# State update between the residual passes of two chunks, and constant products in TensorE's waits ahead of the first gather

## The chip, the cores and the metric

The kernel runs on one core of one Trainium2 chip. The metric is the device time of one execution in microseconds (us). TensorE multiplies, VectorE and ScalarE work on rows and on what TensorE leaves in PSUM, GpSimd (POOL) issues the gathers and scatters, SyncE (SP) issues the loads and stores.

## The reference, cut to what matters

One decoder layer for a prompt of 1024 tokens and 8 sample tokens: a norm, a projection `z = h @ W_in`, a matrix memory (mLSTM) of 4 heads in chunks of 128 tokens beside a causal convolution, an output projection with a residual, a second norm, and a mixture of 32 experts of which each token takes two.

```python
# one chunk of the mLSTM: output, then the state for the next chunk
num = einsum(s, v) + a_inter * (q @ C);  h = num / max(|den|, exp(-m))
C_new = decay * C + einsum(wl, k, v)
# behind the chunk
x  = x + g1 * (concat(hm, hc) @ w_out)
h2 = rms_norm(x) * (1 + sc2) + sh2
x  = x + g2 * hier_moe(h2)     # router logits, top-1 group, top-2 experts, 32 experts
```

## The kernel before

The work has three parts: projections and convolution (to about 380 us), the chunks (to about 610 us), and the experts and the final norm (to the end). Each engine has its own instruction list, written out by hand in program order; semaphores tie the lists together. There is no planner: what stands ahead of an instruction on its engine runs ahead of it.

**The chunks.** The prompt has 8 chunks c of 128 tokens, and each chunk gives one tile of output rows. TensorE (`pe_rest`, loop at L1166 and on) runs, for chunk c: `inputs(c)`, with the decay matrices (L1000, L1003), the transposes of the tile `h2` of chunk c-3 (L1085, `h2_transpose`), the scores (L1011) and the transposes of V and K (L1020, L1023); then `out_conv(c-1)`, `heads_turned(c-1)` (L1051), the router `slot` (L1100, ranks at L1106, L1108, lists at L1119), `out_heads(c-1)` (both halves of the output products are L1059), `from_state(c)` (L1030), `state(c)` (L1038, which gives `kv_ps`) and `numerator(c)` (L1044). `h2_transpose(i)` waits for `h2` of tile i, for the ScalarE copy of the tile before, and for the state `caug` of chunk i+2, since it writes the banks from which VectorE reads the state products. The transposes of V write a bank that the `h2T` copy reads, and wait for it.

**VectorE** runs for chunk c, in `dve_rest`: `state(c-1)` (L804: four updates of `caug`, one for each head), `numerators(c-1)` (L820), `heads(c-1)`, `scores(c)`, `head_scale`, `feats`, then `slot_read` (L733 and on), `tile_h2(c-2)` (L710, L711), `routed` (L753 to L781: one-hot rows, first maxima; about 20 short instructions) and `tile_x2(c-1)`. The last is the residual in two passes: `y = y * gate` in PSUM (L697), once the output products are done, and `x2 = x2 + y` (L699), which gives `x2_ready`. In chunk 6 the sample rows are routed too, behind the residual. `state(7)` stands behind the loop.

**ScalarE** runs for chunk c: `decay(c)` (L487), `tile_h2T(c-3)` (L461, the copy of the transposes), `values(c)`, `head_rstd(c-1)`, `from_state(c)` (L502) and `tile_stats(c-1)` (L450 to L453: the norm of x2, which waits for `x2_ready`). **SP** stores x2 and h2 of each tile (L332, L334) and loads the x rows two tiles ahead.

**Behind the last chunk** TensorE runs `out_heads(7)`, `h2_transpose(6)`, `slot(7)`, `h2_transpose(7)`, `slot(8)`, `slot(9)`, `slot(10)`, each of which waits for VectorE or ScalarE, whose lists stand in the same order. VectorE then writes the expert lists (L1522, L1523), and POOL issues the gather of expert 0's rows (L1328), which TensorE transposes (L1650).

**The experts.** SP loads the weights: those of experts 0 and 1 once the last `h2` is there, then it waits for the first two gathers (L1261), then experts 2 and 3, and each further expert when the products of the one four ahead are done (L1245 gate and up, L1252 down). ScalarE and VectorE split each weight into a high and a low part (L1394, L1400; L1512, L1517), and TensorE multiplies (L1663, L1683). Experts with over 128 rows get further turns.

Of the kernel before, what the change touches and what calls it, by code (L numbers as in the profile page):

```python
# [22 lines left out]
P = 128  # L23
# [3 lines left out]
NC_ = T // P  # L27
# [82 lines left out]
def build(nc, x_prompt, x_sample, c_prompt, c_sample, C0, n0, m0, cache, w_ada, b_ada, norm1_g, w_in,  # L110
# [12 lines left out]
    with ExitStack() as ctx:  # L123
        sems = {}

        def sem(name):
            if name not in sems:
                sems[name] = ctx.enter_context(nc.semaphore(name))
            return sems[name]

        def step(name):

            return sem("steps_" + STEP[name][0])
# [15 lines left out]
        def sb(scope, name, shape, dt=F32):  # L149
            return scope.enter_context(nc.sbuf_tensor(name, shape, dt))  # L150
# [9 lines left out]
        ps = ctx.enter_context(nc.psum_tensor("ps", [P, 8, 512], F32))  # L160
# [3 lines left out]
        ident = sb(ctx, "ident", [P, P])  # L164
        ones = sb(ctx, "ones", [P, P])
# [434 lines left out]
        def dve_rest(dve, chain):  # L600
# [80 lines left out]
            def c0_update(c):  # L681
                for b in (2 * c - 2, 2 * c - 1):
                    dve.wait_ge(sem("c0_scaled"), H * (b + 1))
                    dve.wait_ge(sem("vB_ps"), b + 1)
                    for h in range(H):
                        dve.scalar_tensor_tensor(out=c0(b, h), in0=ps[:, YB + b % 2, h * DH:(h + 1) * DH],
                                                 scalar=sm[:, 9, h * S + b:h * S + b + 1], in1=c0(b, h),
                                                 op0=ALU.mult, op1=ALU.add).then_inc(sem("cnew_ready"), 1)

            def tile_x2(i, n):  # L690

                b = i % 2
                y = ps[0:n, YB:YB + 2, :].rearrange("p b n -> p (b n)")
                dve.wait_ge(sem("y_ps"), i + 1)
                if i == 0:
                    dve.wait_ge(sem("bcv_ready"), 3)
                chain(dve.tensor_tensor(y, y, bcv[:, 0, :], ALU.mult))  # L697
                dve.wait_ge(sem(f"row_in{b}"), 16 * (i // 2 + 2))
                dve.tensor_tensor(x2[0:n, b, :], x2[0:n, b, :], y, ALU.add).then_inc(sem("x2_ready"), 1)  # L699

# [12 lines left out]
            def sample_x2():  # L713
                dve.wait_ge(sem("fold_in"), 16 * 9)
                dve.wait_ge(step("fold_y_ps"), after("fold_y_ps"))
                dve.tensor_tensor(h2f, ps[:, 0, 0:2 * P], fold_row(0), ALU.mult).then_inc(step("fold_y_read"), 1)
                dve.wait_ge(step("fold_y_read"), after("fold_y_read"))
                dve.tensor_tensor(x2f, x2f, h2f, ALU.add).then_inc(step("fold_x2"), 1)
# [64 lines left out]
            def routed(k):  # L783
                if k >= 1:
                    places(k - 1)
                route(k)

            def scores(c):
                dve.wait_ge(sem("s_ps"), c + 1)
                dve.wait_ge(sem("wx_ready"), 4 * (c + 1))  # L790
                if c:
                    dve.wait_ge(sem("num_ps"), c)
                dve.scalar_tensor_tensor(out=sT[:, :, :], in0=ps[:, 0, :].rearrange("p (h t) -> p h t", h=H), scalar=QK,
                                         in1=wx[:, :, :], op0=ALU.mult, op1=ALU.mult).then_inc(sem("sT_ready"), 1)
                dve.wait_ge(sem("k_ps"), c + 1)
                if c:
                    dve.wait_ge(sem("kv_ps"), c)
                dve.scalar_tensor_tensor(out=kw[:, :, :], in0=ps[:, 2, :].rearrange("p (h t) -> p h t", h=H), scalar=QK,
                                         in1=bc(wx[:, :, P - 1:P], DH), op0=ALU.mult, op1=ALU.mult).then_inc(sem("kw_ready"), 1)

            def state(c):
                dve.wait_ge(sem("kv_ps"), c + 1)
                for h in range(H):
                    dve.scalar_tensor_tensor(out=caug[:, h, :], in0=caug[:, h, :], scalar=dec[:, h, c:c + 1],  # L804
                                             in1=ps[:, 2 + h // 2, (h % 2) * VA:(h % 2) * VA + VA],
                                             op0=ALU.mult, op1=ALU.add).then_inc(sem("caug_ready"), 1)
# [10 lines left out]
            def numerators(c):  # L817
                dve.wait_ge(sem("num_ps"), c + 1)
                dve.wait_ge(sem("n2_ready"), 4 * (c + 1))
                dve.tensor_tensor(num[:, :, :].rearrange("p (a h) d -> p a h d", a=2),  # L820
                                  ps[:, 4:6, 0:2 * VA].rearrange("p a (h d) -> p a h d", h=2),
                                  n2s[:, :, :].rearrange("p (a h) d -> p a h d", a=2), ALU.add).then_inc(sem("num_ready"), 1)
# [36 lines left out]
            query_rows()  # L859
            heads(0)  # L860
            for c in range(1, NC_):
                if c >= 2:
                    state(c - 1)
                if 2 <= c <= 5:
                    c0_update(c - 1)
                if c >= 2:
                    numerators(c - 1)
                    if c == 4:
                        sample_x2()
                    heads(c - 1)  # L870
                scores(c)
                head_scale(c - 1)
                feats(c - 1)
                if c == 1:
                    sample_heads()
                    sample_centre()
                if c == 2:
                    sample_feats()
                if c >= 3:
                    slot_read(POS[c - 3])  # L880
                if c == 6:
                    routed(POS[c - 3])
                if c >= 2:
                    tile_h2(c - 2, P)
                if c == 6:
                    slot_read(SMP)
                    tile_x2(c - 1, P)
                    routed(SMP)
                else:
                    if c >= 3:  # L890
                        routed(POS[c - 3])
                    tile_x2(c - 1, P)
                if c == 4:
                    sample_h2()
            state(NC_ - 1)
            numerators(NC_ - 1)
            heads(NC_ - 1)
            dve.wait_ge(sem("caug_ready"), 1 + H * NC_)
# [47 lines left out]
        def pe_rest(pe):  # L946
# [87 lines left out]
            def state(c):  # L1034
                pe.wait_ge(sem("vaug_ready"), c + 1)
                pe.wait_ge(sem("kw_ready"), c + 1)
                for h in range(H):
                    mm = pe.matmul(ps[:, 2 + h // 2, (h % 2) * VA:(h % 2) * VA + VA], kw[:, h, :], vaug[:, h, :],  # L1038
                                   start=True, stop=True)
                mm.then_inc(sem("kv_ps"), 1)  # L1040
# [38 lines left out]
            def h2_transpose(i, n):  # L1079
                pe.wait_ge(sem("h2_ready"), i + 1)  # L1080
                if i:
                    pe.wait_ge(sem("h2T_ready"), i)
                pe.wait_ge(sem("caug_ready"), 1 + H * min(i + 3, NC_))
                for k in range(KD):
                    mm = pe.transpose(ps[:, 2 + k // 4, (k % 4) * P:(k % 4) * P + n], h2[0:n, :].rearrange("t (p k) -> t k p", k=KD)[:, k, :],  # L1085
                                      ident[0:n, 0:n])
                mm.then_inc(sem("h2T_ps"), 1)
# [35 lines left out]
            def slot(k):  # L1123

                if k < NT:
                    mm = router(k, rows[SEQ[k]])
                else:
                    pe.wait_ge(sem("slot_read"), k)
                if 1 <= k <= NT:
                    mm = rank(k - 1, rows[SEQ[k - 1]])  # L1130
                if k == NT:
                    mm = counts()
                if k >= 2:
                    mm = listed(k - 2, rows[SEQ[k - 2]])
                mm.then_inc(sem("lg_ps"), 1)

            def state_queries():
                pe.wait_ge(sem("c0_in"), 64)
                pe.wait_ge(step("query_ready"), after("query_ready"))
                pe.wait_ge(sem("num_ready"), 1)  # L1140
                for b in range(S):
                    for h in range(H):
                        mm = pe.matmul(ps[32 * h:32 * h + S, 5, QR], query(h, b), c0(b, h),
                                       start=(b == 0), stop=(b == S - 1), skip_group_check=True)
                mm.then_inc(step("qcr_ps"), 1)
# [81 lines left out]
            out_heads(NC_ - 1)  # L1227
            h2_transpose(NC_ - 2, P)
            slot(NT - 2)
            h2_transpose(NC_ - 1, P)  # L1230
            slot(NT - 1)
            slot(NT)
            slot(NT + 1)
            moe_pe(pe)


# [1078 lines left out]
```

## Time and profile before

| what | value |
|---|---|
| median of the runs | 1021.9 us (1021.04 to 1026.14, 3 runs) |
| profiled execution, its own time | 1022.85 us |
| its span, first to last instruction | 1021.1 us |
| busy: TensorE, weight loads, VectorE, ScalarE, POOL | 904.9, 743.5, 757.5, 499.9, 191.1 us |
| mean granted clock of TensorE | 0.943 |
| chain that ended last | PE 76%, DVE 8%, DMA 7%, ACT 4%, issue 3% |
| from 590, 600, 610 us, 10 us each: TensorE busy | 6.78, 4.35, 2.67 us |
| the same: granted clock | 0.53, 0.50, 0.50 |
| the same: busy share of the DMA engines | 0.70, 1.01, 0.25 |
| from 650 to 900 us, each 50 us: TensorE busy, DMA share | 50.00 us, 0.97 or 0.98 |

A time in the trace counts from the first instruction. The granted clock is the share of full speed: 1.00 is 2.4 GHz, 0.50 is 1.2 GHz. A busy TensorE is not TensorE at its peak, since matmuls overlap and their ends are modelled. An instruction on float32 operands appears as two in the trace: 4 products in the code are 8 rows.

### The profile page before, as it was taken

Reading aid. Unit: us, or ns where it says so; the run is one execution under the profiler, and the core shown is the slowest. Engines: PE = TensorE matmul, PEld = TensorE weight load, DVE = VectorE, ACT = ScalarE, POOL = GpSimd, SP = SyncE. Lnnn points to the kernel's source line nnn. Section 1 sums busy time; section 2 is a strip of 40 time slices with the busy share of each in tenths; the row PEclk is TensorE's granted clock in tenths of the full one; section 3 lists DMA queues with packets and bytes.
Section 4 is the critical chain, followed back from the end, with each engine's and each line's share of the span. In section 5 each row is a group of like instructions: output and inputs, shape, how many; then the busy total and the mean of one; then the engine's idle time right before and its main releaser. Section 6 shows DMA issues by size and latency. Waiting matters only on the chain.

```text
span 1021.1 us, 12971 instructions
## 1 busy us (share of the span) xinstructions
PE 904.9 (89%) x4995; PEld 743.5 (73%) x4995; DVE 757.5 (74%) x1030; ACT 499.9 (49%) x635; POOL 191.1 (19%) x152
## 2 busy tenths in 40 slices
PE   4499999989999999999998956999999999989800
PEld 2298998979999885556665555888888888878700
DVE  4541389978998565666756658899999999989567
ACT  5441221131212164324211126888888888878367
POOL 1100000000000000000000004345444433457234
PEclk9899999999999999999998956999999999999965
DMA  8962811111211072111213278999999999989374
GB/s 340 347 265 73 340 46 39 42 42 8 77 42 45 1 251 72 62 68 43 81 42 119 82 288 311 384 376 383 385 381 381 385 384 386 410 318 410 140 319 195
DMA packets 65554, 213.46 MB, mean 209 GB/s; under 512 B 14300, under 2 KB 35792, under 8 KB 47558
## 3 DMA queue, kind: packets, MB, share of 16 engines
q1 hardware_dynamic: 54550, 195.70, 50.4%
q0 software_dynamic: 10944, 16.94, 4.5%
q8 instruction: 40, 0.66, 0.3%
q14 instruction: 20, 0.16, 0.0%
HBM read 199.25 MB, written 34.64 MB: 229 GB/s over the span
## 4 chain that ended last, share of the span: by engine, by line
PE 76%; DVE 8%; DMA 7%; ACT 4%; issue 3%; SPq 1%; POOL 1%; POOLq 0%; DVEq 0%; ACTq 0%
PE ps L2222 27%; PE ps L1663 15%; PE ps L1059 11%; PE ps L1683 7%; PE ps L1650 3%; DMA wada<-in_w_ada 2%; DMA eraw<-in_w_up 2%; DMA expert_results<-ysb,scur 2%; PE ps L2189 2%; PE ps L1100 1%; SPq L1726 1%; DVE elo L1512 1%; PE ps L1219 1%; PE ps L1003 1%; DVE ps L1637 1%
## 5 line engine op out<-in xcount | busy, mean ns | idle before, releaser
L1512 DVE TENSOR_TENSOR elo<-eraw,ehi 128x2048 fp32r<-128x2048 f32 x72 | 161.4, 2283 | 0.0
L2111 DVE SCALAR_TENSOR_TENSOR z<-z,wdT 128x1024 f32<-128x1024 f32 x120 | 146.2, 1281 | 0.8
L1394 ACT ACTIVATE ehi<-eraw 128x2048 fp32r<-128x2048 f32 x72 | 134.1, 1908 | 6.0 <-DMA eraw<-in_w_gate 3.1
L2222 PE MATMUL ps<-hhi,whi 128*128 128x344 f32 x576 | 124.9, 326 | 10.5 <-ACT hhi L1951 7.6
L1929 ACT ACTIVATE z<-ps 128x1032 f32<-128x1032 f32 x24 | 24.8, 1034 | 208.2 <-PE ps L2222 208.2
L2222 PE MATMUL ps<-hhi,wlo 128*128 128x344 f32 x576 | 123.3, 323 | 0.0
L2222 PE MATMUL ps<-hlo,whi 128*128 128x344 f32 x576 | 122.4, 321 | 0.0
L1059 PE MATMUL ps<-wout,z 128*128 128x512 f32 x256 | 113.3, 595 | 1.9 <-DVE z L850 1.0
L2222 PEld LDWEIGHTS ps<-hhi,whi 128*128 128x128 f32 x576 | 97.9, 190 | 13.3 <-issue 13.2
L2222 PEld LDWEIGHTS ps<-hhi,wlo 128*128 128x128 f32 x576 | 98.7, 191 | 0.0
L2222 PEld LDWEIGHTS ps<-hlo,whi 128*128 128x128 f32 x576 | 96.8, 189 | 0.0
L2084 DVE TENSOR_TENSOR wlo<-wraw,whi 128x1024 fp32r<-128x1024 f32 x22 | 26.9, 1224 | 82.7 <-ACT whi L1923 82.7
L1059 PEld LDWEIGHTS ps<-wout,z 128*128 128x128 f32 x256 | 47.4, 190 | 56.0 <-issue 54.7
L1517 DVE TENSOR_TENSOR dlo<-draw,dhi 128x2048 fp32r<-128x2048 f32 x36 | 82.5, 2292 | 0.0
L1663 PE MATMUL ps<-ehi,xhi 128*128 128x512 f32 x288 | 79.2, 419 | 2.1 <-issue 2.1
L1325 POOL MEMSET xg<- 128x2048 f32 x1 | 1.8, 1804 | 409.5 <-DVE marks L899 409.5
L1663 PE MATMUL ps<-ehi,xlo 128*128 128x512 f32 x288 | 71.2, 389 | 0.0
L1663 PE MATMUL ps<-elo,xhi 128*128 128x512 f32 x288 | 71.1, 389 | 0.0
L1339 POOL DMA_INDIRECT expert_results<-ysb,lists x27 | 67.0, 2480 | 20.5 <-ACT ysb L1420 16.2
L1400 ACT ACTIVATE dhi<-draw 128x2048 fp32r<-128x2048 f32 x36 | 69.5, 1932 | 0.0
L1328 POOL DMA_INDIRECT xg<-h_scratch,glists x32 | 34.7, 1084 | 169.9 <-PE ps L1650 130.5
L1573 DVE TENSOR_TENSOR xlo<-ps,xhi 128x1024 fp32r<-128x1024 f32 x36 | 44.1, 1225 | 29.5 <-ACT xhi L1404 29.5
(401 smaller groups left out, 1531.0 us busy)
## 6 DMA issues: line engine op xcount, KB each, us to landing
eraw<-in_w_gate SPq DMA_DIRECT2D x36, 1024.0 KB, 13.1
eraw<-in_w_up SPq DMA_DIRECT2D x36, 1024.0 KB, 15.9
draw<-in_w_down SPq DMA_DIRECT2D x36, 1024.0 KB, 16.4
wada<-in_w_ada SPq DMA_DIRECT2D x24, 1024.0 KB, 15.1
wraw<-in_w_in SPq DMA_DIRECT2D x12, 1024.0 KB, 5.4
y<-expert_results SPq DMA_DIRECT2D x3, 2048.0 KB, 16.1
xt<-in_x_prompt SPq DMA_DIRECT2D x8, 512.0 KB, 10.8
wout<-in_w_out SPq DMA_DIRECT2D x2, 2048.0 KB, 9.7
```

Of the source, the lines that this page charges most:

```text
L1059: mm = pe.matmul(ps[0:n, bank + a, :], lhs, wout[:, k, a * 512:(a + 1) * 512], start=(k == H), stop=(k == H - 1))
L1328: pool.indirect_dma_start(out=xg[:, b, :], out_offset=None, in_=h2_dram, in_offset=bass.IndirectOffsetOnAxis(ap=at, axis=0), bounds_check= ...
L1339: pool.indirect_dma_start(out=ye_dram, in_=ysb[:, b, :], in_offset=None, out_offset=bass.IndirectOffsetOnAxis(ap=at, axis=0), bounds_check ...
L1394: act.activation(ehi[:, s % 2, i, :, :], eraw[:, s, i, :, :], ACT.Copy).then_inc(sem("ehi_ready"), 1)
L1400: act.activation(dhi[:, s % 2, :, :], draw[:, s, :, :], ACT.Copy).then_inc(sem("dhi_ready"), 1)
L1512: dve.tensor_tensor(elo[:, s, i, :, :], eraw[:, s, i, :, :], ehi[:, s % 2, i, :, :].bitcast(F32), ALU.subtract)\
L1517: dve.tensor_tensor(dlo[:, s, :, :], draw[:, s, :, :], dhi[:, s % 2, :, :].bitcast(F32), ALU.subtract)\
L1573: dve.tensor_tensor(xlo[:, b, :, :], ps[:, 0:2, :].rearrange("p a (k n) -> p (a k) n", k=4), xhi[:, b, :, :].bitcast(F32), ALU.subtract).t ...
L1663: mm = pe.matmul(ps[:, 2, :].rearrange("p (i f) -> p i f", i=2), x[:, b, k, :], w[:, :, k, :], start=(i + k == 0), stop=(i == 2 and k == K ...
L1683: mm = pe.matmul(ps[:, 4 + 2 * b + a, :], x[:, j, :], w[:, j, a * 512:(a + 1) * 512], start=(i + j == 0), stop=(i == 2 and j == 1))
L2111: dve.scalar_tensor_tensor(out=z[:, GB0 + b, PAD:SC], in0=z[:, U0 + b, w:w + T], scalar=wdT[:, b, w:w + 1], in1=z[:, GB0 + b, PAD:SC], op0 ...
L2222: mm = pe.matmul(ps[0:n, bank + c, 0:TW], w(k), h[:, k, c * TW:(c + 1) * TW], start=first, stop=last)
```

## The change

`state(6)` moves from the head of VectorE's chunk 7 to between the two passes of `tile_x2(5)`, and `state(7)` from behind the loop to between the two passes of `tile_x2(6)`. TensorE gets 11 products of the constants `ones` and `ident` into bank 0 of PSUM, which nothing reads in that stretch: two behind `slot(7)`, one behind the last transposes, four, one and three behind `slot(8)`, `slot(9)` and `slot(10)`.

```diff
-            def tile_x2(i, n):
+            def tile_x2(i, n, between=None):
...
                 chain(dve.tensor_tensor(y, y, bcv[:, 0, :], ALU.mult))
+                if between is not None:
+                    state(between)
                 dve.wait_ge(sem(f"row_in{b}"), 16 * (i // 2 + 2))
                 dve.tensor_tensor(x2[0:n, b, :], x2[0:n, b, :], y, ALU.add).then_inc(sem("x2_ready"), 1)
...
             for c in range(1, NC_):
-                if c >= 2:
+                if 2 <= c <= 6:
                     state(c - 1)
...
                 if c == 6:
                     slot_read(SMP)
-                    tile_x2(c - 1, P)
+                    tile_x2(c - 1, P, c)
                     routed(SMP)
                 else:
                     if c >= 3:
                         routed(POS[c - 3])
-                    tile_x2(c - 1, P)
+                    tile_x2(c - 1, P, c if c == 7 else None)
...
-            state(NC_ - 1)
             numerators(NC_ - 1)
...
+            def keep_clock(n):
+
+                for _ in range(n):
+                    pe.matmul(ps[:, 0, :], ones[:, :], ident[:, :].rearrange("p (o n) -> p o n", o=1).broadcast_to([P, 4, P]),
+                              start=True, stop=True)
...
             h2_transpose(NC_ - 2, P)
             slot(NT - 2)
+            keep_clock(2)
             h2_transpose(NC_ - 1, P)
+            keep_clock(1)
             slot(NT - 1)
+            keep_clock(4)
             slot(NT)
+            keep_clock(1)
             slot(NT + 1)
+            keep_clock(3)
             moe_pe(pe)
```

## Rows read from the trace of the kernel before

**Rows 1.** Timeline, 534 to 547: start us, us, engine, line, operation [idle before <-releaser].

```profile
535.11 1.06 PE L1038 MATMUL ps<-vaug,kw 128*128 128x130 f32 x8
...
536.15 1.22 DVE L699 TENSOR_TENSOR x<-x,ps 128x1024 f32<-128x1024 f32 x1
...
537.40 1.06 ACT L450 ACTIVATE z<-x 128x1024 f32<-128x1024 f32 x1 [0.94 <-DVE x L699]
...
539.02 1.12 ACT L487 ACTIVATE wx<-ps,rowsT 128x128 f32<-128x128 f32 x4
...
542.14 1.94 PE L1085 MATMUL ps<-ident,h 128*128 128x128 f32 x8 [3.78 <-DVE caug L804]
...
544.12 1.02 ACT L461 ACTIVATE h2T<-ps 128x1024 f32<-128x1024 f32 x1 [3.98 <-PE ps L1085]
...
545.59 0.93 PE L1020 MATMUL ps<-ident,z 128*128 128x128 f32 x4
```

**Rows 2.** Timeline, 564 to 569.

```profile
564.52 1.06 PE L1038 MATMUL ps<-vaug,kw 128*128 128x130 f32 x8
...
565.16 1.22 DVE L699 TENSOR_TENSOR x<-x,ps 128x1024 f32<-128x1024 f32 x1
...
566.30 1.12 DVE L804 SCALAR_TENSOR_TENSOR caug<-caug,dec,ps 128x130 f32<-128x130 f32 x4
...
567.57 1.13 PE L1085 MATMUL ps<-ident,h 128*128 128x128 f32 x8 [1.10 <-DVE caug L804]
...
568.54 7.03 PE L1059 MATMUL ps<-wout,z 128*128 128x512 f32 x16
```

**Rows 3.** Timeline, 587 to 618.

```profile
587.89 1.97 PE L1100 MATMUL ps<-wr,h2T 128*128 128x36 f32 x16 [1.11 <-ACT h2T L461]
...
590.14 0.61 PE L1119 MATMUL ps<-ohm,ohp 128*128 128x32 f32 x4
...
592.86 1.97 PE L1085 MATMUL ps<-ident,h 128*128 128x128 f32 x8 [2.11 <-DVE h L711]
...
595.95 3.63 PE L1100 MATMUL ps<-wr,h2T 128*128 128x36 f32 x16 [1.11 <-ACT h2T L461]
...
605.58 0.61 PE L1106 MATMUL ps<-emk,ustrict 128*128 128x32 f32 x2 [4.30 <-DVE emk L778]
...
607.28 1.04 PE L1119 MATMUL ps<-ohm,ohp 128*128 128x32 f32 x4
...
609.67 1.03 PE L1119 MATMUL ps<-ohm,ohp 128*128 128x32 f32 x4 [1.35 <-DVE ohp L755]
...
612.08 1.24 POOL L1328 DMA_INDIRECT xg<-h_scratch,glists  x1 [38.68 <-DVE glists L1523]
...
615.58 1.97 PE L1650 MATMUL ps<-ident,xg 128*128 128x128 f32 x8 [4.88 <-DMA xg<-h_scratch,glists]
```

**Rows 4.** Windows of 1 us: us, PE busy (instructions), granted clock, DMA share, GB/s.

```profile
512.00:513.00 1.00, 1.00 (x8) 0.56 0.00 0
...
515.00:516.00 1.00, 1.00 (x6) 0.73 0.00 0
...
590.00:591.00 1.00, 0.75 (x7) 0.81 0.59 238
...
610.00:611.00 1.00, 0.70 (x4) 0.50 0.48 197
```

**Rows 5.** Waits of SP, landings of gathers, of gate and up weights (early, late), ScalarE's waits.

```profile
SPq L1261 <- DMA xg<-h_scratch,glists: 21.4, 1, 21.4
...
DMA to landing us min/median/max: 3.5/8.4/9.6
...
DMA to landing us min/median/max: 8.2/10.9/13.4
...
DMA to landing us min/median/max: 17.5/19.3/21.3
...
ACT ehi L1394 <- DMA eraw<-in_w_up: 1.3, 2, 0.9
```

## The prediction

> **What bounds the kernel now.** I read the windows first, then the timeline of the stretch that the diff touches, then the DMA landings. In the residual passes and the routing TensorE runs nearly without a pause, and where it pauses the end of the kernel moves with it: the pauses there are the subject. The first is in front of the transposes of tile 4: they start at 542.14 after 3.78 us of waiting for `caug`, which VectorE updates only after it has routed the sample rows, and they then take 1.94 us where the same transposes of tile 5 take 1.13 us [rows 1, 2]. The second is the same wait one chunk later, 1.10 us [rows 2]. The others stand in a row behind the last residual pass: 2.11 us for the last `h2`, 1.11 us for its copy, 4.30 us for the last routing, 1.35 us for the one-hot rows, 4.88 us for the first gather [rows 3]. The clock falls to 0.50 in the microsecond from 590 and is at 0.50 still at 610 [rows 4], so the work between these waits runs at 1.2 GHz: the last full router with its ranks takes from 595.95 to 601.28 (the next row's start less its wait), 5.33 us, where the one before, mostly at 2.4 GHz, took from 587.89 to 590.75, 2.86 us [rows 3].
>
> Behind that stretch TensorE is busy without a pause for more than 250 us, but the DMA engines are as full. The landing time of the gate and up weights grows from a median of 10.9 us to 19.3 us, and late in the stage ScalarE waits 0.9 us for them [rows 5]: there the transfers set the pace. So the question for the expert stage is when its transfers start. Those of experts 0 and 1 start at the last `h2`, and end about 610.5 (share 0.48 in the window from 610) [rows 4]; those of expert 2 on wait 21.4 us for the two first gathers [rows 5], and the engines run empty in it: their share is already 0.48 in the microsecond from 610. The gather is thus the event to follow: both TensorE and the transfers hang on it.
>
> **State update, chunk 6.** Four instructions move from behind the routing of the sample rows to between the two residual passes of tile 5. Nothing is added. They cannot start before the state products end at 536.17 [rows 1], and they take 1.12 us [rows 2]: `caug` is there at 537.3 instead of just before 542.14. TensorE then goes on to the transposes as soon as it has its decay matrices, at 538.4 (542.14 less 3.78). What is late next: the second pass, which stood at 536.15, ends about 538.5 instead of 537.4, and behind it on ScalarE's queue stand the statistics (537.40), the decays (1.12 us from 539.02) and then the copy of `h2T` (1.02 us) [rows 1]. All of it comes 1.2 us later, so the copy, free of its wait for TensorE, runs from 541.3 to 542.3, and the transposes of V, which need its bank, start at 542.4 instead of 545.59 [rows 1]. Saved: 3.2 us of the 3.8 that stand in the wait. VectorE does the same work in another order, so its `heads` start at the same time. On SP's queue the store of tile 5 comes 1.2 us later, and nothing asks for it before tile 7 is loaded, two output products further on; on POOL's queue nothing stands there. VectorE's new wait, for the state products, holds up only that second pass. Bounds: 3.6 us (the wait, less the copy's remainder) if the half clock also goes away; 1.6 us if the half clock, which cost 0.81 us on the transposes, falls on two such groups of the following work.
>
> **State update, chunk 7.** The state products end at 565.58 instead of at the end of the second pass at 566.38, so the four updates start about 0.7 us earlier and the transposes at 566.9 instead of 567.57. But the output products behind the transposes wait for the second pass, which now ends at 567.9: they start at 568.0 instead of 568.54 [rows 2]. Saved: 0.5 us, between 0 and 0.7. The statistics of tile 6 move back by 1.5 us and the copy of tile 5's transposes behind them, and `heads` of chunk 7 by 0.5 us; TensorE asks for both only behind its output products, which take 7.03 us [rows 2]. Together the last `h2`, and with it the weights of experts 0 and 1, come 3.7 us earlier.
>
> **The fills.** 11 products, 22 instructions of 128x512, are added. The output products have the same shape: 16 of them take 7.03 us, 0.43 us each with the overlap taken off [rows 2]. At 2.4 GHz the fills are 1.7, 0.9, 3.4, 0.9 and 2.6 us against waits of 2.11, 1.11, 4.30, 1.35 and 4.88 us [rows 3]: each lies beside work of VectorE, ScalarE or the gather's transfer that TensorE waits for, and costs nothing; without that cover it costs its own length. If the clock stays at 2.4 GHz they save the half clock: 0.85 us on the transposes (1.97 against 1.13), 2.47 us on the last router (5.33 against 2.86), and by the same ratio 1.27 us of the 2.74 us from 605.58 to 608.32 and 0.42 us of the last 1.03 us: 5.0 us [rows 2, 3].
>
> But the clock fell about 590.6 [rows 4], and the first fill stands behind work that ends at 590.75 [rows 3]: it cannot prevent a fall at that place, only bring the clock back. The clock did come back between 515 and 516 while TensorE was busy [rows 4]. I take that case: two products at half clock are 3.4 us instead of a wait of 2.1 us, so the last transposes come 1.3 us later, and from there on the clock is full: 5.0 - 1.3 = 3.7 us. A fill that runs at full clock but covers a fall a little later loses less. At 512 to 513 the clock was falling with TensorE's busy share at 1.00, behind the short matmuls that open a chunk [rows 4]. The Trainium skill (TensorE: Matmul & The Clock Gate, "Why this matters for your kernels") advises against idle gaps between bursts as what drops the clock; by that rule alone the fills hold it throughout and the sum takes 5.0 us. The row speaks against relying on it.
>
> **The first gathers.** Their lists come 3.7 + 3.7 = 7.4 us earlier, so the first is issued at 604.7 instead of 612.08 [rows 3], while the weights of experts 0 and 1, only 3.7 us earlier, end about 606.8. For 2 us they share the engines. A gather lands after 3.5 us at the least and 8.4 us in the middle, 9.6 us at most, of those of this stage [rows 5]; bounds of the loss 0 and 6.1 us. The weights are done 2 us after the first issue, so I take 0.4 us. The Trainium skill (Trainium Kernel Development and Optimization, "Key Constraints") says that transfers of all queues run on the same 16 engines and interleave; if it held for the whole gather, rival 2 would be the result.
>
> **Sum.** 3.2 + 0.5 + 3.7 - 0.4 = 7.0 us. The profiled execution took 1022.85 us (span 1021.1, and 1.75 outside it), which gives 1015.8; the median of the runs is 1021.9, 0.95 below it, so the forecast for the median is 1014.9 us.
>
> **Rivals.** (1) The clock stays up throughout: 3.7 + 5.0 - 0.4 = 8.3 us, 1013.6. For it: the fills leave only 0.2 to 0.9 us of each wait. Against: where the clock fell. (2) The gather, now under weight traffic, lands as gathers later in the stage do, 8.4 instead of 3.5 us: 7.4 - 4.9 = 2.5 us, 1019.4. Against: the traffic ends 2 us after the issue. (3) The transfers alone set the end of the stage, and all that counts is when the first weights start: 3.7 us, 1018.2. For it: the growing landing times. Against: the engines stand idle before the gathers land, so they restart with them. (4) Slower: the clock falls and the fills never bring it back. Then they run at 3.4, 1.7, 6.9, 1.7 and 5.2 us against waits of 2.11, 1.11, 4.30, 1.35 and 4.88 us: 5.2 us too long in all, against 3.7 us saved by the state updates: 1023.4. It decides at the fill of four, if its instructions take 0.86 us each. (5) The state updates give nothing, since something else releases TensorE there, and the fills give 3.3: 1018.6.
>
> **Chances.** Forecast 0.50; rival 1, 0.25; rivals 2, 3 and 5 together 0.19; rival 4, 0.06. A measurement of this kernel can tell 0.5%, 5.1 us, from no change; the limit is 1016.8. The first two cases are faster but for the bad end of the forecast (the chunk 6 term at its low bound and a gather that takes 1 us more than said: 4.4 us), for which I take off 0.03: faster 0.72. Rivals 2, 3 and 5 lie within 0.5%, and so does most of rival 4: same 0.26. Slower 0.02, the end of rival 4 where the state updates give nothing either (5.2 us lost). The range starts 1.8 us below rival 1, for its chunk 6 term at the high bound (0.4) and the spread of the runs, at 1011.8, and reaches up to rival 3, at 1018.3.
>
> **What the profile after would show.** Chunk 6: transposes of tile 4 right behind the decay matrices, no wait for `caug`, and a wait of about 2 us of the V transposes for the `h2T` copy instead. Chunk 7: `caug` ahead of the second pass, output products 0.5 us earlier. Fills: 22 instructions, of 0.43 us or 0.86 us, and the last router at about 2.9 us instead of 5.3. Gathers: first landing within 4 us of its issue. SP's loads for expert 2 about 7 us earlier. A first gather landing later than 5 us after issue, or a wait of ScalarE for weights longer than 3 us near the end of the stage, would make the forecast wrong.

## The result, and the profile after

The kernel after takes 1020.32 us (median of 20 runs, 1016.89 to 1025.58), the kernel before 1023.00 us (20 runs, 1020.76 to 1030.27). The ratio over all the runs is 0.9962, interval 0.9945 to 0.9979: 3.9 us faster, between 2.1 and 5.6; the two medians alone lie 2.7 us apart and the two lowest runs 3.9. Nine of the 20 runs before lie at 1026.0 us or above and one after lies above 1023, a split that the last section traces to a stretch ahead of the change, so part of the difference may be chance. The forecast was 7.0 us. The direction was right and the size was not: 1020.32 lies above the whole range, and the gain is under the 5.1 us that the prediction named as its limit.

The profiled execution after took 1021.01 us (span 1019.2), that of before 1022.85 us (span 1021.1), so this pair differs by only 1.9 us. It is already 1.35 us apart at the state products of chunk 6, which start at 533.76 instead of 535.11 [rows 1], ahead of every changed instruction. So the changed part is read by intervals from that point on, not by positions.

First TensorE's timeline after, from the state products of chunk 6 to the expert rows. Columns as in [rows 1].

```profile
533.76 1.06 PE L1039 MATMUL ps<-vaug,kw 128*128 128x130 f32 x8
...
536.95 1.16 PE L1086 MATMUL ps<-ident,h 128*128 128x128 f32 x8
...
541.03 0.93 PE L1021 MATMUL ps<-ident,z 128*128 128x128 f32 x4 [2.04 <-ACT h2T L461]
...
542.61 8.03 PE L1060 MATMUL ps<-wout,z 128*128 128x512 f32 x16
...
563.79 1.13 PE L1086 MATMUL ps<-ident,h 128*128 128x128 f32 x8 [0.50 <-DVE caug L806]
564.88 7.10 PE L1060 MATMUL ps<-wout,z 128*128 128x512 f32 x16
...
575.17 8.83 PE L1060 MATMUL ps<-wout,z 128*128 128x512 f32 x16
583.84 1.05 PE L1086 MATMUL ps<-ident,h 128*128 128x128 f32 x8
...
588.70 3.48 PE L1141 MATMUL ps<-ident,ones 128*128 128x512 f32 x4
591.97 1.25 PE L1086 MATMUL ps<-ident,h 128*128 128x128 f32 x8
593.07 1.02 PE L1141 MATMUL ps<-ident,ones 128*128 128x512 f32 x2
594.34 1.98 PE L1101 MATMUL ps<-wr,h2T 128*128 128x36 f32 x16 [0.25 <-ACT h2T L461]
...
597.04 3.68 PE L1141 MATMUL ps<-ident,ones 128*128 128x512 f32 x8
...
612.33 1.59 PE L1662 MATMUL ps<-ident,xg 128*128 128x128 f32 x8 [4.38 <-DMA xg<-h_scratch,glists]
```

Three things are to be seen. The wait of 3.78 us for `caug` in front of the transposes of tile 4 is gone, and a wait of 2.04 us for the `h2T` copy stands two groups later, as foretold. The first fill takes 3.48 us for two products, 0.87 us an instruction, which is half clock, and what follows it is back at full clock. And of the three groups of output products shown, all of one shape, two are long: 8.03 and 8.83 us where [rows 2] had 7.03.

The windows after say why. Columns: stretch, its length, busy time of TensorE (instructions), of its weight loads, VectorE, ScalarE and POOL, granted clock, DMA share, GB/s.

```profile
541.00:545.00 4.00, 3.97 (x12) 2.71 (x13) 3.71 (x16) 1.10 (x3) 0.00 (x0) 0.57 0.66 265
...
575.00:579.00 4.00, 4.00 (x8) 1.77 (x8) 3.57 (x10) 0.00 (x0) 0.00 (x0) 0.57 0.00 0
...
589.00:593.00 4.00, 4.00 (x12) 1.92 (x11) 3.75 (x15) 0.00 (x0) 0.00 (x0) 0.57 0.32 116
600.00:610.00 10.00, 6.42 (x26) 3.14 (x24) 6.66 (x28) 2.12 (x2) 2.23 (x2) 1.00 0.94 384
```

The clock falls at 541 and at 575, in both cases with the output products, TensorE's longest groups in this stretch, behind it. In the kernel before it also fell near the first of these places, but onto the transposes of tile 4, which take 1.94 instead of about 1.1 us there [rows 1], and from 575 to 579 it was whole:

```profile
541.00:545.00 4.00, 2.86 (x14) 2.89 (x15) 3.79 (x15) 0.88 (x1) 0.00 (x0) 0.50 0.95 322
...
575.00:579.00 4.00, 4.00 (x32) 3.57 (x31) 0.83 (x3) 0.27 (x1) 0.00 (x0) 1.00 0.00 0
```

From 600 to 610 us the clock is 1.00 where it was 0.50, which is what the fills are there for.

The intervals, each from the start of one group to the start of the next, in us:

| from, to | before | after | forecast | measured |
|---|---|---|---|---|
| state products of chunk 6, V transposes | 10.48 | 7.27 | -3.2 | -3.21 |
| to the state products of chunk 7 | 18.93 | 20.31 | 0 | +1.38 |
| to the transposes of tile 5 | 3.05 | 2.45 | -0.5 | -0.60 |
| to the transposes of tile 6 | 18.16 | 20.05 | 0 | +1.89 |
| to the expert lists | 25.23 | 21.72 | -3.7 | -3.51 |
| sum to the lists | 75.85 | 71.80 | -7.4 | -4.05 |
| first gather, issue to transposes of its rows | 3.50 | 5.65 | +0.4 | +2.15 |
| these transposes to the last instruction | 405.52 | 406.87 | 0 | +1.35 |
| state products of chunk 6 to the last instruction | 485.99 | 485.44 | -7.0 | -0.55 |

From the lists to the issue of the gather it takes 1.12 us in both. The state updates were to bring 3.7 us at the transposes of tile 6 and brought 0.54; the fills brought 3.51 of 3.7. The lists come 4.05 us earlier in place of 7.4, and in this execution all but 0.55 us of that is lost again behind them.

### The profile page after: what moved, and what is told of

Same layout as the page of the kernel before. It is cut to its first block, busy times and chain, and to the rows that moved or that the text cites. A ratio compares the mean times of both kernels' runs of the same rounds, so it can differ in the third digit from the quotient of the medians.

```text
span 1019.2 us, 13014 instructions
## 1 busy us (share of the span) xinstructions
PE 913.0 (90%) x5017; PEld 743.2 (73%) x5017; DVE 757.2 (74%) x1030; ACT 499.7 (49%) x635; POOL 189.1 (19%) x152
## 4 chain that ended last, share of the span: by engine, by line
PE 76%; DVE 7%; DMA 5%; ACT 5%; issue 4%; SPq 1%; POOL 1%; POOLq 0%; ACTq 0%; DVEq 0%
PE ps L2234 27%; PE ps L1675 16%; PE ps L1060 11%; PE ps L1695 7%; PE ps L1662 3%; DMA wada<-in_w_ada 2%; PE ps L2201 2%; PE ps L1101 1%; DVE elo L1524 1%; DMA expert_results<-ysb,scur 1%; DMA wout<-in_w_out 1%; SPq L1738 1%; ACT ehi L1406 1%; PE ps L1226 1%; DVE ps L1649 1%
## 5 line engine op out<-in xcount | busy, mean ns | idle before, releaser
L1060 PE MATMUL ps<-wout,z 128*128 128x512 f32 x256 | 116.1, 607 | 1.9 <-DVE z L852 1.0
```

Source lines behind the costliest of these rows:

```text
L1060: mm = pe.matmul(ps[0:n, bank + a, :], lhs, wout[:, k, a * 512:(a + 1) * 512], start=(k == H), stop=(k == H - 1))
```

## Experiments

A profile is one execution of one kernel, and medians of 10 to 12 runs carry an interval of 2 to 3 us to either side. So the profiles say in which interval something happens, and the medians whether it is there over many executions. All kernels compute the whole reference; added products of constants are read by nothing.

**e1, the state updates alone.**

```diff
-            keep_clock(2)   # and the other four calls
```

> State updates moved, no fills. Theory (the moves work as forecast, 3.7 us up to the output products of chunk 7, but half-clock stretches of TensorE now fall into its long products and take part of it back): V transposes of chunk 7 start 2.8 to 3.6 us earlier against the last state products before them, as in the changed kernel; time 1 to 2.5 us below before (ratio 0.9975 to 0.999). Rival (all of it reaches the end): 3.7 us below (0.9964). Rival (the expert stage hides it): 0.

Measured: ratio 1.0015 (0.999 to 1.004), 1024.46 against 1022.28 us: no gain, below even the 1 to 2.5 us that the theory left. Its profile has the same 2.04 us wait and the same long output products:

```profile
549.40 0.64 PE L1021 MATMUL ps<-ident,z 128*128 128x128 f32 x4 [2.04 <-ACT h2T L461]
...
550.69 8.33 PE L1060 MATMUL ps<-wout,z 128*128 128x512 f32 x16
...
583.55 8.83 PE L1060 MATMUL ps<-wout,z 128*128 128x512 f32 x16
```

**e2, the fills alone.**

```diff
-                if 2 <= c <= 6:
+                if c >= 2:
                     state(c - 1)
-                    tile_x2(c - 1, P, c)
+                    tile_x2(c - 1, P)
-                    tile_x2(c - 1, P, c if c == 7 else None)
+                    tile_x2(c - 1, P)
+            state(NC_ - 1)
             numerators(NC_ - 1)
```

> Fills, state updates where they were. Theory (the gather collides with the first weights): the last h2 and so the weights start as before, the gather's list comes 3.5 to 5 us earlier, so the gather meets 3 to 4 us of weight traffic and lands 5.5 to 6.5 us after its issue instead of 3.5; net 1.5 to 2.5 us below before (0.9976 to 0.9985). Rival (no collision, the forecast's price of 0.4 us): 3.3 us or more below (0.9968). Rival (fills run at half clock): no gain or slower.

Measured: ratio 0.9964 (0.9937 to 0.9991), or 3.7 us. From the state products of chunk 6 to the transposes of tile 6 it takes 50.60 us (before 50.62), from there to the lists 21.38 us (before 25.23). The fills alone give as much as the whole change. The gather's rows are transposed 4.56 us after its issue, so the collision is there, but smaller than this theory's 5.5 to 6.5 us.

**e3, the kernel as changed, again.**

> The changed kernel again, on the chip of the other three: ratio 0.9945 to 0.998 as in its 20 runs. If the two parts are independent it is the sum of the other two. The profile shows whether the half-clock stretches fall elsewhere in another execution: the theory says that the times of transposes, routers and the first expert products differ between executions of this same kernel by 1 to 2 us each; the rival, that they are a fixed property of the order of work, says they are as in the first profile within 0.2 us.

Measured: ratio 0.9973 (0.9951 to 0.9994), 1019.03 us. Its profile has the intervals of the table within 0.03 us down to the lists, 50.08 and then 21.72 us, with the same 8.03 (here 8.04) and 8.83 us products. The gather's rows are transposed 4.11 us after its issue, not 5.65: what belongs to the change is the 50.08 us, what belongs to one execution is 1.5 us of the gather and 2.9 us behind it. From the lists to the last instruction the same kernel took 409.20 us here and 413.64 us in the first profile (before 410.14), so here all of the 4.05 us is still there at the end.

**e4, products of constants at the start of the experts.** The kernel as changed, with two products behind the first expert's transposes and three behind its gate and up products, where the clock of the profile after falls again.

```diff
                 x_transpose(e, e % 2, 16 * (e // 2 + 1))
+                if e == 0:
+                    hold(2)
                 if e >= 1:
                     gate_up(e - 1, (e - 1) % NS)
+                if e == 1:
+                    hold(3)
```

> The changed kernel with two more constant products behind the transposes of expert 0 and three behind the gate and up products of expert 0, where TensorE waits 2.5 and 3.0 us. Theory (the clock falls behind those waits and the first products of expert 1 run at 1.2 GHz: 5.8 and 2.1 us for what takes 5.5 in all at full clock): gate and up products of expert 1 take 5.5 us, and the time is 1 to 2 us below the changed kernel (ratio to before 0.9945 if the changed kernel has 0.996). Rival (the transfers set the end of the expert stage): no difference to the changed kernel, and ScalarE waits longer for weights near expert 30.

Measured: ratio 0.9977 (0.9957 to 0.9998), 1019.56 us, not to be told from e3. From the transposes of the first expert's rows to the sixth gate load it takes 23.24 us, in e3 23.27. The clock fell all the same, now on the next group:

```profile
621.35 2.74 PE L1712 MATMUL ps<-ident,ones 128*128 128x512 f32 x6
626.05 0.44 PE L1683 MATMUL ps<-ident,hid 128*128 128x128 f32 x2 [1.96 <-DVE hid L1591]
...
627.23 3.56 PE L1675 MATMUL ps<-ehi,xhi 128*128 128x512 f32 x8
```

TensorE waits 1.96 us for `hid` behind the fill: VectorE sets the pace at the start of the experts. The theory, that holding the clock there shortens the stage, fell.

**e5, two products in front of the scores of chunk 7.** The kernel as changed, with two products where TensorE waits 2.04 us for the copy.

```diff
                     h2_transpose(c - 3, P)
+                if c == 7:
+                    hold(2)
```

> The changed kernel with two constant products ahead of the scores of chunk 7, which lie in TensorE's new wait of 2.0 us for the h2T copy. Theory (the moved state update only exchanges the old wait for half-clock stretches in the output products behind it): the time from the V transposes to the state products of chunk 7, 20.3 us in every profile with the update moved and 18.9 without, returns to 18.9, and the time is 1 to 2 us below the changed kernel (ratio to before about 0.995). Rival (the 20.3 us are a lasting cost of the order of work on VectorE or ScalarE, not of the clock): 20.3 us stay, time as the changed kernel.

```profile
544.86 1.16 PE L1088 MATMUL ps<-ident,h 128*128 128x128 f32 x8
545.85 1.88 PE L1143 MATMUL ps<-ident,ones 128*128 128x512 f32 x4
...
548.94 0.63 PE L1023 MATMUL ps<-ident,z 128*128 128x128 f32 x4 [0.32 <-ACT h2T L461]
...
549.85 7.03 PE L1062 MATMUL ps<-wout,z 128*128 128x512 f32 x16
...
581.40 7.13 PE L1062 MATMUL ps<-wout,z 128*128 128x512 f32 x16
```

In its profile the wait is 0.32 us, the groups of output products take 7.03 to 7.13 us, and the windows from 546 to 550 and from 578 to 582 have a clock of 1.00. The stretch to the transposes of tile 6 takes 46.70 us instead of 50.08 (before 50.62): 3.9 us of the foretold 3.7. The runs do not show it so plainly: ratio 0.9961 (0.9939 to 0.9983), 1018.53 us, with three of 12 runs at 1013.2 to 1015.1 and the others at 1017.4 to 1022.85.

**e12, the state updates and these two products, and none of the fills.** This is e5 without the five `keep_clock` calls, or e1 with `hold(2)`.

> State updates moved and the two products in chunk 7, without the 11 fills behind the last chunk. Theory (the moves are worth the forecast's 3.7 us once the clock does not fall into the output products): from the state products of chunk 6 to the transposes of tile 6 46.7 us instead of 50.1 (moved, not held) and 50.6 (before), and time 3 to 4 us below before, ratio 0.9960 to 0.9971, where the moves alone gave 1.0015. Rival (held or not, the moves give nothing): ratio above 0.999.

Measured: ratio 0.9961 (0.9938 to 0.9985), 1018.3 us, where e1 has 1.0015 (0.999 to 1.004); the intervals do not meet. Part of this distance is the split of the runs told of in the last section: six of e1's 12 runs lie at 1025.9 or above and one of e12's. Without these the medians are 1021.4 and 1018.2 us, 3.3 us apart. The profile:

```profile
538.50 1.88 PE L1143 MATMUL ps<-ident,ones 128*128 128x512 f32 x4
540.22 1.05 PE L1014 MATMUL ps<-z 128*128 128x128 f32 x8
541.59 0.63 PE L1023 MATMUL ps<-ident,z 128*128 128x128 f32 x4 [0.32 <-ACT h2T L461]
...
542.49 7.03 PE L1062 MATMUL ps<-wout,z 128*128 128x512 f32 x16
```

46.69 us to the transposes of tile 6, as in e5, and behind them 25.58 us to the lists (before 25.23). All five profiles with both moves and these two products have 46.69 or 46.70 us there (e5, e9, e10, e11, e12), and all four with both moves and without them have 50.08 or 50.09 (after, e1, e3, e4). This pair, two products apart, shows that the moved updates are worth their foretold size and that the clock took it.

**e6, the fills and four products in the wait of 3.8 us, with the updates where they were.** Does a held clock alone do it?

```diff
+                if c == 7:
+                    hold(4)
                 if c >= 3:
                     h2_transpose(c - 3, P)
```

> Fills only (state updates where they were before), and four constant products in the 3.8 us wait for the state ahead of the transposes of tile 4. Theory: the clock does not fall in that wait, so the transposes take 1.16 us instead of 1.94 and the V transposes start 2.6 us behind the first ones instead of 3.4; 0.8 to 1.5 us below fills only (ratio to before 0.995). Rival (the fall of the clock is only moved to the next long product): no gain, the 18.9 us from V transposes to state products become 20.3.

Measured: ratio 0.9968 (0.9946 to 0.999), 1018.9 us; 49.21 us to the transposes of tile 6 in its profile, 1.4 less than before. The runs show no gain on e2 (0.9964). So by the profiles the half clock at the transposes of tile 4 is worth 1.4 us, and with the updates moved as well the stretch gives 3.9.

**e7 and e8, one of the two moves with the fills.** e7 moves `state(6)` alone, e8 `state(7)` alone. The edit of e7:

```diff
-                    tile_x2(c - 1, P, c if c == 7 else None)
+                    tile_x2(c - 1, P)
+            state(NC_ - 1)
             numerators(NC_ - 1)
```

> Fills and the move of the chunk 6 update, the chunk 7 update behind the loop as before. Theory: this move carries the gain of the wait (3.2 us up to the V transposes) and also the loss (20.3 us instead of 18.9 to the next state products, 20.0 instead of 18.2 from the transposes of tile 5 to those of tile 6), so net within 0.7 us of fills only, on either side. Rival (the loss belongs to the chunk 7 move): 18.2 us stay in the last interval and the time is 3 us below fills only.

> Fills and the move of the chunk 7 update only. Theory: chunk 6 as in fills only (3.4 us and 18.9 us), 0.6 us gained ahead of the transposes of tile 5, 18.2 to 18.3 us from there to those of tile 6: ratio to before as fills only, 0.9964, or 0.5 us better. Rival (this move causes the half clock in the last output products): 20.0 us in that interval and 1 to 2 us above fills only.

Measured: 0.9974 (0.9949 to 0.9999) and 0.9974 (0.9951 to 0.9996), no difference in the runs. In the profiles the stretch takes 48.79 and 49.94 us. The first long group of output products belongs to `state(6)` (8.15 us in e7, 7.03 in e8); the second belongs to neither alone (7.13 us in both), only to both together (8.83 in the kernel after, e1 and e3). e5 removed it as well, with two products 35 us ahead of it. So where the clock falls next hangs on where it fell or didn't before.

**e9, the down weights of expert 1 behind the gathers.** e5, with SP's wait for the two gathers between the gate and up weights and the down weights of expert 1.

```diff
-                if e == 2:
+                gate_up_load(sp, e, e, None)
+                if e == 1:
                     sp.wait_ge(sem("xg_in0"), 16)
                     sp.wait_ge(sem("xg_in1"), 16)
-                gate_up_load(sp, e, e, None)
                 down_load(sp, e, e, None)
```

> The kernel held in chunk 7 (e5), with the down weights of expert 1 loaded behind the first two gathers instead of ahead of them. Theory (a gather that meets weight traffic lands later, 4.1 to 5.8 us after its issue against 3.5 without): 1 MB less is ahead of the gathers, so the first lands 3.5 to 3.7 us after its issue, and the loads of expert 2 start 0.6 to 2 us earlier against the lists; time 0.5 to 1.5 us below e5. Rival (the landing time has nothing to do with that traffic): it stays above 4 us, time as e5.

```profile
606.23 1.24 POOL L1348 DMA_INDIRECT xg<-h_scratch,glists  x1 [34.23 <-DVE glists L1543]
...
609.71 1.16 PE L1670 MATMUL ps<-ident,xg 128*128 128x128 f32 x8 [2.20 <-DMA xg<-h_scratch,glists]
```

The rows are transposed 3.48 us after the issue (e5: 4.09; before: 3.50), so it was the weight traffic that held the gather up. The other profiles agree: in before, e1, e9 and e12 the DMA engines are at a share of 0.12 to 0.19 in the second microsecond behind the issue, and it takes 3.48 to 3.50 us; in the other ten they are at 0.79 to 1.08 there, and it takes 4.09 to 5.82 us. But ScalarE then waits 9.0 us in 9 waits for up weights, after 0.6 us in one in the kernel after:

```profile
ACT ehi L1414 <- DMA eraw<-in_w_up: 9.0, 9, 1.5
```

Counted from the state products of chunk 6, the sixth gate load comes 9.9 us earlier than before and the 32nd 7.6 us; from the one to the other it takes 244.27 us where before, after and e5 all take 241.97. Ratio 0.9965 (0.9939 to 0.9991): nothing gained on e5's.

**e10, the loads of expert 2 later.** e5, where SP also waits for the transposes of the second expert's rows.

```diff
                     sp.wait_ge(sem("xg_in1"), 16)
+                    sp.wait_ge(sem("xgT_ps"), 2)
```

> e5 with the loads of experts 2 and on held back by one more wait, for the transposes of expert 1, some 4.5 us later. Rival (the transfers set the pace of the expert stage from the start): all of it reaches the end, time 4 to 5 us above e5. Theory (TensorE sets it, and the transfers have about 1 us in hand by expert 30 in the kernel before, 2 to 3 us in the changed ones): 1 to 3.5 us above e5, and ScalarE waits for weights near expert 30 by as much. No link at all: within 0.5 us.

Measured: the loads start 4.1 us later behind the lists, and ScalarE waits 6.2 us in 7 waits for up weights; 0.9962 (0.9936 to 0.9989), 1018.83 us, not to be told from e5 by the runs. In the profiles it is: from the lists to the last instruction it takes 413.68 us instead of e5's 409.60. Of these 4.1 us 2.55 lie ahead of the `x2` loads, within the theory's range. The other 1.5 us lie behind them, where e11 has them too with its loads not delayed. So in that execution the transfers did not have 4 us to spare.

**e11, two products in the last long wait.** e5, with two products in front of the transposes of `hid` at the last but two expert, where TensorE waits 2.59 us in e5 and the clock falls behind it.

```diff
+                if e == NE - 2:
+                    pe.wait_ge(sem("tlo_ready"), e - 1)
+                    for _ in range(2):
+                        pe.matmul(ps[:, 3, :], ones[:, :], ident[:, :].rearrange("p (o n) -> p o n", o=1).broadcast_to([P, 4, P]),
+                                  start=True, stop=True)
                 if e >= 1:
                     hid_transpose(e - 1)
```

> e5 with two constant products in TensorE's wait of 2.0 to 3.0 us behind the down products of expert 28. Theory (in most profiles the clock falls behind that wait and the gate products of expert 30 take 2.7 to 3.3 us instead of 2.1, the transposes 1.6 to 1.9 instead of 1.0): the fall goes away, the time from the loads of expert 32 to the x2 loads is 33.6 us instead of 35.2, and the time is 0.5 to 1.5 us below e5. Rival: the fall only moves, 35.2 us stay.

First e5, then e11, the same place, and then the kernel before:

```profile
904.41 0.69 PE L1691 MATMUL ps<-ident,hid 128*128 128x128 f32 x2 [2.59 <-DVE hid L1599]
904.89 1.91 PE L1670 MATMUL ps<-ident,xg 128*128 128x128 f32 x8
906.46 2.72 PE L1683 MATMUL ps<-ehi,xhi 128*128 128x512 f32 x8
```

```profile
896.43 1.88 PE L1726 MATMUL ps<-ident,ones 128*128 128x512 f32 x4
898.60 0.44 PE L1691 MATMUL ps<-ident,hid 128*128 128x128 f32 x2 [0.30 <-DVE hid L1599]
898.88 1.05 PE L1670 MATMUL ps<-ident,xg 128*128 128x128 f32 x8
899.68 2.09 PE L1683 MATMUL ps<-ehi,xhi 128*128 128x512 f32 x8
```

```profile
905.96 0.44 PE L1671 MATMUL ps<-ident,hid 128*128 128x128 f32 x2 [3.04 <-DVE hid L1579]
906.23 1.04 PE L1650 MATMUL ps<-ident,xg 128*128 128x128 f32 x8
```

From the 33rd of the 36 gate loads to the first `x2` load it takes 33.62 us instead of 35.17. That this is the work of the two products is not shown: before, e2, e8, e9 and e12 take 33.59 to 33.66 us there without them, with waits of 2.01 to 3.04 us and no fall behind them, and the eight other profiles 35.13 to 35.20. Ratio 0.9917 (0.9885 to 0.9949), 1014.7 us by six runs, 1014.24 to 1016.34: the lowest median, 8.5 us below the kernel before. But e5's two lowest runs are lower still (1013.2 and 1013.48), so what sets the medians apart may be that none of the six runs of e11 met the disturbance told of below in full.

## Why the prediction was wrong, by its own steps

**State update, chunk 6: the step that failed.** Its mechanism came out: `caug` early, no wait for it, 2.04 us for the copy instead of about 2, V transposes 3.21 us earlier for 3.2. What failed is the choice between the bounds. The low bound, 1.6 us, was written for the case in which the half clock falls on two such groups of following work; I took the value in which it costs nothing further. It fell on more than that: compared with e12, the stretch to the state products of chunk 7 takes 27.58 instead of 25.90 us and the one from there to the transposes of tile 6 takes 22.50 instead of 20.79. These 3.4 us are the gap between the forecast 7.4 and the measured 4.05 us at the lists. The removed wait had been followed by short transposes, the cheapest place for a half clock; without it the clock fell behind the 2.04 us wait and lay under products of 128x512. A price of 0.81 us on short transposes was no measure for that. Even the low bound was too kind, since the second fall, at 575, has no wait right ahead of it that I could have pointed to: by e7 and e8 it comes with both moves together. Why the clock fell there stays open.

**State update, chunk 7.** The transposes came 0.60 us earlier behind the state products, and the output products 0.48 us (3.54 instead of 4.02) for 0.5: right.

**The fills.** 3.51 us for 3.7 in the profiles, 3.7 us by the runs of e2. The first fill ran at half clock for 3.48 us (forecast 3.4), the last router with its ranks took 2.70 us (594.34 to 597.04) where 2.86 was forecast and 5.33 stood before. Rival 4 falls with this. One reading was wrong: that the fills leave only 0.2 to 0.9 us of each wait does not hold for the last, where 4.88 less 2.6 leaves 2.3 us; 4.38 us of waiting were left there and the clock was at 0.50 again by 613. The Trainium skill (TensorE: Matmul & The Clock Gate, "Why this matters for your kernels") warns of idle gaps. The trace agrees at 541, where the clock fell behind a wait of 2.04 us and stayed up in e5 and e12 with 0.32 us left of it. It does not agree for 575, where TensorE was busy for 4.00 of 4.00 us at a clock of 0.57, nor for the place of e11, where the kernel before waited 3.04 us and kept its clock.

**The gather.** 0.4 us was forecast; 2.15, 0.61 and 0.6 us are shown in the profiles of the kernel after, e3 and e5. The mark that I set, later than 5 us after the issue, was passed in the first (5.65), and in e6 (5.82) and e7 (5.23). Rival 2 (4.9 us) did not come. The mechanism, weight traffic under the gather, is shown by e9; why the same kernel has 5.65 once and 4.11 the other time is not. More may hang on it than the landing: from the lists to the last instruction these three profiles take 412.3 to 413.6 us, and the ten others whose loads are not held back 409.0 to 410.7. Whether the late gather causes this was not tested.

**The sum and the rivals.** The lists came 4.05 us earlier and the runs say 3.9 us. That these agree is in part luck: in the first profile 0.55 us of it is left at the end, in e3's all of it. By the gain of 3.9 us rival 3 (3.7) is nearest, by the time rival 2 (1019.4), by its content rival 5 (updates worth nothing and fills 3.3 us), for another reason than it gave: nothing else released TensorE, the clock took the gain back. Rival 3, transfers as the bound, was not the case for this change, but e9 shows it close by: with the sixth load 9.9 us early, 2.3 us were lost again to transfers. The chances had 0.72 on faster by over 0.5%, drawn from a lower end of the forecast that held 1.6 us for the clock and 1 us for the gather; a half clock that can fall anywhere should have had a case of its own.

**What stays open.** e5 and e12 differ by 3.9 us at the lists in their profiles and not at all in their medians (1018.53 and 1018.3), and e2, e5, e6, e9, e10 and e12 all lie at 0.996 to 0.997. In the profiles the difference lasts to the last instruction: from the state products of chunk 6 it takes 478.02 us in e5, 481.58 in e12, 481.31 in e2 and 485.99 before, and e5's lowest run is 4.2 us below e12's. One profile each does not say how often a pattern of the clock occurs, so how much of e5's 7.9 us at the lists is there in an average execution is not settled.

## What to carry to other kernels

A removed wait is worth what the profile shows only if the clock doesn't fall at the next one: look at what TensorE does behind the wait that takes its place, and price half clock on that work, not on the work it lay on before. Products of constants into a free bank are a cheap trial for it, and they belong in front of the long products, in the same change as the removed wait. With effects of 4 us in 1020, compare intervals between fixed instructions in the profiles and not positions, and trust a median only with its interval.

## What the runs showed of the hardware that I had not expected

**The clock fell with TensorE busy.** At 575 to 579 in the kernel after it was 0.57 with a busy time of 4.00 us, behind short matmuls (ranks and lists, 128x32). The same group of 16 products took 7.03, 8.03, 8.15, 8.33 or 8.83 us, by where the fall lay. And not every wait was followed by a fall: before has one of 3.04 us at 903 with the clock at 1.00 from 895 to 915.

**The same code meets the clock in different patterns.** Far ahead of any changed code the profile of e2 has half clock where that of the kernel before has full. Before, then e2:

```profile
406.00:410.00 4.00, 4.00 (x28) 3.07 (x27) 3.86 (x13) 1.85 (x7) 0.00 (x0) 1.00 0.19 75
434.00:438.00 4.00, 4.00 (x15) 2.09 (x14) 3.05 (x10) 3.33 (x11) 0.00 (x0) 1.00 0.00 0
```

```profile
406.00:410.00 4.00, 4.00 (x14) 2.86 (x14) 3.83 (x14) 0.93 (x5) 0.00 (x0) 0.50 0.11 42
434.00:438.00 4.00, 4.00 (x20) 3.78 (x19) 3.75 (x16) 2.16 (x5) 0.00 (x0) 0.50 0.00 0
```

The state products of chunk 6 start at 541.53 to 542.13 us in the profiles that have it (e1, e2, e5, e6) and at 533.76 to 536.70 in the others, and these four executions took 1021.48 to 1028.63 us. e9 and e11, at 536.70 and 536.36, have some of it: a clock of 0.83 from 402 to 412 and 0.86 from 428 to 440, where those below them have 1.00. The 20 runs of the kernel before stand in two groups, 11 from 1020.8 to 1023.5 and 9 from 1026.0 to 1030.3, which this would explain. The Trainium skill (TensorE: Matmul & The Clock Gate, "What's actually happening") says that the unit that sets the clock runs free of the kernel, so that the same kernel meets it differently from run to run; these profiles agree, as far as different kernels with the same code in that stretch can.
